# All expert weights in 8 KB runs, gathered rows turned by sixteen quarter products

**Profile.** One profiled execution on the slowest core, in us unless ns is written; L12 is line 12 of the kernel. 1 busy time (PEld: TensorE's weight loads), 2 busy tenths in 40 slices (PEclk: granted clock), 3 DMA queues, 4 the chain that ended last, 5 costly groups with the idle time before them and its releaser, 6 DMA issues.

```text
span 789.1 us, 11176 instructions
## 1 busy us (share of the span) xinstructions
PE 615.2 (78%) x4606; PEld 410.2 (52%) x4606; DVE 347.6 (44%) x597; ACT 159.4 (20%) x383; POOL 125.3 (16%) x144
## 2 busy tenths in 40 slices
PE   3689999999997885999974798777887878885800
PEld 2459999888884652444343554333443434433400
DVE  2462350655514377575566243333333343341438
ACT  1342350234330356132230100000000000000100
POOL 3000000100000202000003133322322232232210
PEclk9869996999998756999975798999989898997955
DMA  9981330211119855211449999999999999999242
GB/s 291 345 200 54 62 107 1 67 55 54 55 51 309 288 156 151 77 54 54 144 137 310 405 395 388 384 388 401 404 398 389 377 389 390 387 393 359 67 131 113
DMA packets 92622, 181.08 MB, mean 229 GB/s; under 512 B 23476, under 2 KB 56092, under 8 KB 92564
## 3 DMA queue, kind: packets, MB, share of 16 engines
q1 hardware_dynamic: 79012, 161.17, 56.0%
q0 software_dynamic: 10240, 14.10, 7.0%
q10 hardware_dynamic: 3312, 5.00, 1.9%
HBM read 174.02 MB, written 16.68 MB: 242 GB/s over the span
## 4 chain that ended last, share of the span: by engine, by line
PE 39%; SPq 34%; DVE 8%; DMA 8%; ACT 5%; issue 5%; POOLq 0%; DVEq 0%; ACTq 0%
SPq L399 33%; PE bank L1118 9%; PE bank L953 8%; PE bank L901 8%; DMA ring<-in_ada_w_dram 4%; PE bank L1218 3%; DMA ring<-in_moe_w_up_dram 3%; PE bank L855 2%; PE bank L1236 1%; DMA sum_rows<-ye,srci 1%; PE bank L975 1%; PE bank L1004 1%; PE bank L1152 1%; PE bank L992 1%; DVE areaC L1477 1%
## 5 line engine op out<-in xcount | busy, mean ns | idle before, releaser
L1218 PE MATMUL bank<-late_w,xT 128*64 128x256 f32 x672 | 90.3, 429 | 38.3 <-DMA late_w<-in_moe_w_up_dram 28.7
L1218 PEld LDWEIGHTS bank<-late_w,xT 128*64 128x64 f32 x672 | 55.0, 156 | 79.8 <-DMA late_w<-in_moe_w_up_dram 41.4
L564 POOL DMA_INDIRECT sum_rows<-ye,srci x36 | 57.2, 1590 | 203.1 <-DMA sum_rows<-ye,srci 181.1
L1218 PE MATMUL bank<-ring,xT 128*64 128x256 f32 x480 | 64.6, 429 | 23.3 <-DMA ring<-in_moe_w_up_dram 21.5
L1661 DVE COPY xT<-bank 128x512 f32<-128x512 f32 x36 | 24.7, 691 | 111.5 <-PE bank L1204 111.0
L1218 PEld LDWEIGHTS bank<-ring,xT 128*64 128x64 f32 x480 | 38.8, 155 | 53.7 <-DMA ring<-in_moe_w_up_dram 32.1
L802 ACT ACTIVATE sgl<-bank 128x128 f32<-128x128 f32 x36 | 10.0, 277 | 276.6 <-PE bank L1218 276.6
L1677 DVE SCALAR_TENSOR_TENSOR S<-bank,modrt,S 128x512 f32<-128x512 f32 x36 | 27.0, 751 | 76.7 <-issue 41.0
L953 PE MATMUL bank<-ring_r,h_high 128*128 128x256 f32 (+2 forms) x320 | 48.4, 308 | 0.0
L553 POOL DMA_INDIRECT xg<-h_scratch,srci x38 | 40.3, 1061 | 31.1 <-PE bank L1204 17.2
L953 PEld LDWEIGHTS bank<-ring_r,h_high 128*128 128x128 f32 (+1 forms) x320 | 44.4, 200 | 1.4 <-issue 0.9
(11 more groups left out here) (293 smaller groups left out, 887.7 us busy)
## 6 DMA issues: line engine op xcount, KB each, us to landing
ring<-in_ada_w_dram SPq DMA_DIRECT2D x24, 1024.0 KB, 7.9
late_w<-in_moe_w_gate_dram SPq DMA_DIRECT2D x21, 1024.0 KB, 16.0
late_w<-in_moe_w_up_dram SPq DMA_DIRECT2D x21, 1024.0 KB, 21.2
late_w<-in_moe_w_down_dram SPq DMA_DIRECT2D x21, 1024.0 KB, 20.8
ring<-in_moe_w_gate_dram SPq DMA_DIRECT2D x15, 1024.0 KB, 13.3
ring<-in_moe_w_up_dram SPq DMA_DIRECT2D x15, 1024.0 KB, 20.6
ring<-in_moe_w_down_dram SPq DMA_DIRECT2D x15, 1024.0 KB, 20.5
ring<-in_w_in_dram SPq DMA_DIRECT2D x7, 1024.0 KB, 6.0
```

The costliest lines, as they stand in the source:

```text
L564: pool.indirect_dma_start(out=acc_d[:, :], out_offset=bass.IndirectOffsetOnAxis(ap=srci[:, b:b + 1], axis=0), in_=ye[:, a, :], in_offset=None,
L1218: mm = pe.matmul(bank[2 + a][f * C:(f + 1) * C, 0:2 * P], x, w[:, kk, f, :, :], start=(kk == 0), stop=(kk == KD - 1))
```

**Timings so far.**

| what | value |
|---|---|
| median of three runs | 799.55 us |
| the profiled execution's own time | 790.89 us |
| its span in the profile | 789.1 us |
| TensorE busy | 615.2 us (78%) |
| VectorE busy | 347.6 us (44%) |
| ScalarE busy | 159.4 us (20%) |
| GpSimd busy | 125.3 us (16%) |
| mean granted TensorE clock | 0.864 |
| moved by DMA | 181.08 MB in 92,622 packets |

**Reference program.**

```python
def hier_moe(h, rg_w, rg_b, re_w, re_b, w_gate, w_up, w_down):
    ...
    for g in range(N_GROUPS):
        hid = jax.nn.silu(jnp.einsum('td,edf->tef', t, w_gate[g])) * jnp.einsum('td,edf->tef', t, w_up[g])
        y = y + jnp.einsum('tef,efd->td', hid * combine[:, g, :, None], w_down[g])
```

**Change tried.** The rows of a gate or up piece are put on the partitions as 8 consecutive rows each, 8 KB in a run, where there were two runs of 4 consecutive rows. The down piece is put there as 2 consecutive rows for each partition (8 KB in a run) where there were two rows 128 apart. So hidden unit 2n + f now belongs to half f, and the gate and up products read every second weight column. The two half rows of a token are turned separately, each in 8 products of 64 x 64 (a plain product with a block of the identity) that write a quarter of the bank's partitions and 64 columns. `xT` keeps its size and has eight blocks of 64 columns.

```diff
-        xT = sb("xT", [P, 2, 4, P])
+        xT = sb("xT", [P, 2, KD, C])
@@ expert_src
-            if r < 2:
-                return w.rearrange("(h p k) n -> p h k n", h=2, p=P)
-            return w.rearrange("(f p) n -> p f n", p=P)
+            return w.rearrange("(p k) n -> p (k n)", p=P)
@@ load
-                dst = piece(k, r).rearrange("p (h k n) -> p h k n", h=2, k=4) if r < 2 else piece(k, r).rearrange("p (f n) -> p f n", f=NF)
-                sp.dma_start(dst, expert_src(e, r)).then_inc(w_gu[k] if r < 2 else w_dn[k], 16)
+                sp.dma_start(piece(k, r), expert_src(e, r)).then_inc(w_gu[k] if r < 2 else w_dn[k], 16)
@@ turn_x
-                for k in range(4):
-                    mm = pe.transpose(bank[a][:, k * P:(k + 1) * P],
-                                      xg[:, a, :].rearrange("p (n k) -> p k n", k=4)[:, k, :], ident[:, :])
+                for k in range(KD):
+                    for h in range(2):
+                        hs = slice(h * C, (h + 1) * C)
+                        mm = pe.matmul(bank[a][hs, k * C:(k + 1) * C],
+                                          xg[hs, a, :].rearrange("p (n k) -> p k n", k=KD)[:, k, :], ident[hs, hs],
+                                       start=True, stop=True)
@@ gate_up
-                w = wslot(k)[:, 0:2 * KD * UC].rearrange("p (g k f n) -> p k f g n", g=2, k=KD, f=2)
+                w = wslot(k)[:, 0:2 * KD * UC].rearrange("p (g k n f) -> p k f g n", g=2, k=KD, f=NF)
                 for kk in range(KD):
-                    h = kk // 4
-                    x = xT[:, a, kk % 4, h * C:(h + 1) * C]
+                    x = xT[:, a, kk, :]
@@ evac_x
-                dve.tensor_copy(xT[:, a, :, :], bank[a][:, :].rearrange("p (k n) -> p k n", k=4)).then_inc(xe_ev, 1)
+                dve.tensor_copy(xT[:, a, :, :], bank[a][:, :].rearrange("p (k n) -> p k n", k=KD)).then_inc(xe_ev, 1)
```

**Forecast.** The prediction took the weight stream through the full DMA engines as the bound. From 799.5 us it took 5 us off for faster loads and added 3 for the longer turn: 797.5, predicted as 797 us, range 784 to 816.

**Effect.** Run time went up by 3.4%.

| | before | after |
|---|---|---|
| median (lowest to highest) | 797.97 us (795.76 to 800.88) | 817.48 us (813.85 to 828.52) |
| profiled execution, its span | 790.89 us, 789.1 us | 828.52 us, 826.7 us |
| packets in all | 92,622 | 78,809 |

The changed kernel is slower: ratio 1.034, 95% interval 1.021 to 1.048; the medians lie 19.5 us apart (four executions of each; the fourth of the kernel before moved its median from 799.55 to 797.97).

What follows compares the result with a forecast made beforehand.

Steps and rivals of the forecast that it cites:

- The weight stream sets the pace: Where the change acts, 450 to 690 us, full DMA engines at 389 to 391 GB/s bound the kernel, 8.7 us per expert.
- The rate of the longer runs: Expert weight loads: 8 KB runs would stream at about 398 GB/s, 2% more than the 391 with 4 KB runs.
- The 5 us less: Expert weight loads: 2% faster streaming over some 260 us saves 5 us.
- the sum: Whole kernel: 799.5 us, minus 5 for faster loads, plus 3 for the longer turn, gives 797.5 us.
- 3 more: The longer turn on TensorE shows only in the four overflow blocks and the start, adding 3 us.
- The turn: TensorE's turn of token rows: 32 passes take 1.3 us where four products took 0.64 us.
- Reading every second weight column: Gate and up products on TensorE: taken as free; a half-rate read would cost more but was held less likely.
- the strongest way to the other side: Chained scatters wait longer behind longer weight runs: 0.5 us more for each of 30 experts, about 813 us; slower 0.33.

**Why the prediction was wrong, point by point.**

**The main cause.** The longer weight runs delay every scatter, and the scatters form a chain with no slack. Beside 4 KB runs a scatter landed in 7.9 us, beside 8 KB runs in 9.2 (medians, 480 to 560 us, where the DMA engines are full in both). Over 480 to 690 us the medians are 7.8 and 8.5, since the engines are less full there in the changed kernel. Each scatter waits for the one before, so a block takes 9.53 us instead of 8.74, 21.5 us over 27 blocks. This is most of the 27.6 us that the stage, from first gather to end, lost; of the rest, 7.8 us lie ahead of block 1, mostly the longer turn, and 1.7 us came back at the end. With the 8 KB loads alone the kernel took 811.15 us; with the loads put back and all else of the change kept, 792.92 us; the kernel before had 797.5 us (782.07 to 801.33) beside both. With odd blocks scattered into a second sum, so that no scatter waits for its forerunner, the changed kernel took 782.87 us.

**How the delay reaches the end.** GpSimd issues the next gather behind the scatter, and the gather itself lands in 9.0 us where it took 7.0, so gathered rows come late: TensorE waited 37.2 us for them, before 4.8. VectorE, which may not refill a buffer before its scatter has landed, sat idle 137.0 us ahead of that step, before 76.7. Weight slots were freed later, SyncE waited 238.8 us for them, and the DMA engines' share fell from 1.02 to 0.95.

**"The weight stream sets the pace" was right of before, but incomplete.** With the second sum the kernel before gained 7.0 us of its stage, 2.3 of them inside the stream, and the DMA engines were full with it and without it. Two limits lay within about a tenth of a microsecond per block: 8.74 us with the chain, 8.65 us without it.

**The rate of the longer runs was sized rightly, and its gain not collected.** The prediction took 398 GB/s for 8 KB runs, from the rates of 1 KB and 4 KB runs. Measured: 402 in the first 100 us, and 399 to 406 throughout once the chain was relieved. 2 KB runs gave 370. The 5 us less that the sum took for this never came, as the stream was no longer what a block waited for. With odd blocks in a second sum in both kernels the change was worth 1.7 us of stage, where the sum, 5 less and 3 more, had said 2; the sum held once the chain was out of it, each side read from one execution.

**The turn was two thirds dearer than predicted, and cost what the sum said.** The 32 passes keep TensorE busy 2.15 us per block (77.3 us over 36), not 1.3; before it was 0.66. With the loads put back the time from first gather to end was 4.0 us longer, against 3 in the sum, none of it between blocks 1 and 28, as predicted; in whole times 4 us is too little to see. At the start nothing covers the turn: the first three took 6.48 us instead of 2.48.

**Reading every second weight column was nearly free, and the sum had it at nothing.** The 32 gate and up products of a block, without a wait between them and at a granted clock of 1.00, the 2.4 GHz level, took 3.79 to 3.85 us in the changed kernel and with the loads put back, and 3.62 to 3.67 us with packed columns, before and with the 8 KB loads alone. That is 0.17 us per block, 5%. One round in the changed kernel:

```profile
567.16 3.80 PE L1217 MATMUL bank<-late_w,xT 128*64 128x256 f32 x32
```

The Trainium skill, page SBUF — State Buffer, section Specifications (TRN2), says that two reads from each 16-byte line are enough for full bandwidth, which a step of two fp32 numbers still gives; the measured times agree with this to within 5% and no closer.

**The step that failed** is the one that put the chain of scatters outside the sum. It stood there as the strongest way to the other side, "0.5 us more for each of 30 experts gives about 813 us", with a chance of 0.33 for slower. The mechanism was the right one and the size too small: 0.80 us per block. The trace of before said more. From 480 to 700 us 24 of 25 scatters began only when the one before had landed, and VectorE had already waited 38.2 us for scattered buffers. So the chain had no slack: a delay of a scatter counts for every block, and a faster stream can gain little until the chain is shorter (0.09 us per block, by the second sum in the kernel before). For want of this term the forecast of 797 us lies 20 us below the measured 817.48, and the range ended at 816.

**What stays open.** Why a small transfer lands later beside longer runs is argued from the medians and not followed through single packets. And the whole kernels differ by 19.5 us in the median, the stages of the two profiled executions by 27.6; no trace divides the rest.

**What to carry to other kernels.**

When two streams share the DMA engines, look at what the small dependent one does before making the large one's runs longer: a chain of transfers that each wait for the last pays for every lengthening at full price. If such a chain fills its period, break the dependence first (here a second sum, 817.48 and 782.87 us for the two forms of the changed kernel, medians of separate sessions; the second form left that sum out of its output, so the price of adding the two is not in it), and only then lengthen the runs. A rival mechanism for which the trace shows no slack belongs in the sum, not beside it. And compare stages, not whole times, where the part ahead of the change varies by as much as the change is worth.

**What was not expected.**

- A busier TensorE was granted a higher clock. Before, it was busy 78 to 84% in the stretches from 450 to 690 us, and the mean granted clock was 0.95, 0.90 and 0.87, so it spent part of the time at the 1.2 GHz level. With the 8 KB loads alone it was busy 78 to 83% at 0.86 to 0.89. With the loads put back and the longer turn it was busy 90 to 98% at 0.98 to 1.00, nearly all of it at the 2.4 GHz level. Before, a round of gate and up products took 6.64 us where the granted clock was 0.66 (576 to 586 us), and 3.67 us where it was 1.00, so the higher clock may pay for a part of the longer turn; how much was not measured.
- Runs of 8 KB let more weights stand in the queue. With two sums an up piece landed 30 us after its issue with 8 KB runs and 21 us with 4 KB runs (medians, 480 to 690 us), at nearly the same rate (399 to 406 and 390 to 391 GB/s), which makes, as an estimate, about 12 and 8 MB on the way. From 480 to 560 us an issue held SyncE for 2.3 to 4.6 us with 4 KB runs and for 0.33 to 2.3 us with 8 KB runs (later up to 5.3 us), both with two sums. So a long time to landing is no sign of a slow stream.
- Once the weight stream has ended, scatters follow each other after 4.5 us (2.96 and 1.57) in after, as in the kernel before (3.00 and 1.57): run length costs nothing when the runs are gone.
